# Twelve of twenty query and key heads move from the stage before attention into attention

### Which function is being tuned?

```python
x = x + 0.5 * swiglu(rms_norm(x, ffn1_norm), ...)
h = rms_norm(x, mix_norm)
u = h @ w_in                  # 512 Fourier columns | q 8x64 | k 2x64 | v 2x64
f_out = fourier_mixer(u[..., :512], fnet_w, fnet_b)     # Re(FFT2) over positions and channels, then a linear map
q, k = rms_norm(q, q_norm), rms_norm(k, k_norm)         # per head of 64
q, k = apply_axial_rope(q), apply_axial_rope(k)
a_out = softmax(q k^T / 8) v                            # 8 query heads on 2 key heads, over all 2048 positions
x = x + concat([f_out, a_out]) @ w_out
x = x + 0.5 * swiglu(rms_norm(x, ffn2_norm), ...)
y = rms_norm(x, final_norm)
```

### What was edited?

Eight heads come first: the four key heads and the query heads of block 0. Attention begins after them. The other twelve become filling work of three kinds: J (projection), M (sums of squares), N (partners), one head about every 18.5 units of cost, and the scores of a later query block wait for its own head. To make room, the projection weights, the squares and products, the rotary tables and the second cosine matrix lie elsewhere in memory or are loaded later; P has two buffers. A filling unit is not begun until its bank has been free for two steps, and a step takes less than 2.6 units before it stops. Blocks of output projection left for the time after attention have their squares and the copies of their transposes on ScalarE in place of VectorE. The row of the Fourier product at position 1024 is multiplied as 128 rows in place of one, the others zero.

```diff
+FIRST_HEADS = [(0, 0), (0, 1), (0, 2), (0, 3), (0, 4), (1, 0), (2, 0), (3, 0)]
+LATER_HEADS = [(b, c) for b in range(1, 4) for c in range(1, 5)]
     return {"U": 8, "C": 4, "Z": 4, "W": 8, "T": 8, "O": 4, "J": 8, "M": 1, "N": 1}[kind]    # unit_size
@@ filler
-        out = U(3)[2:] + U(1) + C((0, 1)) + U(2) + [("put", "cs", s, 1), ("put", "ldout", s)] + C((2, 3)) + [("Z",)]
-        out += C((4, 5, 6, 7))
...
+        early = U(3)[2:] + U(1) + C((0, 1)) + U(2) + C((2, 3)) + [("Z",)] + C((4, 5, 6, 7)) + PQ(0)
+        for u in early:
+            if cost >= 18.5 * k and k < 9 and not ready:
+                out.append(J[k])
+                ready = [M[k], N[k]]
+                k += 1
...
+            out.append(u)
+            cost += sum(mm_cost(u, i) for i in range(unit_size(u)))
+            if ready:
+                out.append(ready.pop(0))
+        out += [("put", "cs", s, 1)] + ready
+        out += [J[9], J[10], M[9], N[9], J[11], M[10], N[10], ("put", "ldout", s), ("put", "ldshort", s, 2), M[11], N[11]]
+        out += [("put", "back", s, 0)] + PQ(1) + [("put", "back", s, 1), ("put", "back", s, 2)]
@@ attention
-            while pos < len(items) and credit > 0:
+            while pos < len(items) and credit > 0 and spent < 2.6:
...
                 if k == 0:
+                    if freed[self.ring[self.turn % 2]] + 2 > t:
+                        break
+                    if it[0] in "MN" and done_at[("J" if it[0] == "M" else "M",) + it[1:]] + 2 > t:
+                        break
...
                 if k == unit_size(it):
-                    self.put("ev", s, it)
+                    if it[0] in "JM":
+                        late.append(it)
+                    else:
+                        self.put("ev", s, it)
+                    freed[self.bank[(it, s)]] = t + (it[0] == "J")
+                    done_at[it] = t
...
             if t < 256:
                 self.put("E", s, t)
+            while late:
+                it = late.pop(0)
+                self.put("evA", s, it)
+                if it[0] == "J":
+                    self.put("ev", s, it)
             if t + 2 < 256:
                 self.put("S", s, t + 2)
...
+        left = [it[4] for it in items[pos:] if it[0:2] == ("put", "sq")]
+        self.late |= {(s, T) for T in left if T // 4 * 4 in left}
@@ build
-            order = [(b, c) for b in range(4) for c in range(5)]
-            for j, (b, c) in enumerate(order):
+            for j, (b, c) in enumerate(FIRST_HEADS):
                 self.put("pj", s, b, c)
...
+                for T in {1: (0, 1), 2: (2, 3), 3: (4, 5), 4: (6, 7), 5: (8, 9), 6: (10, 11), 7: (12, 13, 14, 15)}.get(j, ()):
                     self.give(("v", s, T))
                     self.put("vv", s, T)
@@ build_program
+        def copied_by(s, n, T):
+            if n == 2:
+                return "hmA" if (s, T) in plan.late else "hmD"
+            return "hmD" if T % 2 else "hmA"
+        def squared_by(s, n, T):
+            return "sqD" if n == 2 and (s, T) not in plan.late else "sqA"
@@ tensor_program, scores
                 if n == 0:
-                    w.wait_ge(*after("qk", (s, 3, 4)))
+                    w.wait_ge(*after("qk", (s, 3, 0)))
+                elif kc == 0 and qb:
+                    w.wait_ge(*after("qk", (s, qb, c + 1)))
@@ scalar_program
+            def squares(s, b, c):
...
+                act.activation(out=sqb[k % 2], in_=bank(proj_bank(s, b, c)), func=AF.Square).then_inc(*tick("qsq", (s, b, c)))
+            def roots(s, b, c):
...
+                act.activation(out=rs_, in_=bank(sum_bank(s, b, c)), func=AF.Ln, bias=eps[:]).then_inc(*tick("ql", (s, b, c)))
+                w.wait_ge(*after("ql", (s, b, c)))
+                act.activation(out=rs_, in_=rs_, func=AF.Exp, scale=-0.5).then_inc(*tick("qr", (s, b, c)))
...
+                elif kind == "evA":
+                    (squares if tag[2][0] == "J" else roots)(tag[1], *tag[2][1:])
```

More of the change, by code:

```diff
@@ L113, in __init__ @@
         self.head = {}
+        self.late = set()
     def put(self, *tag):
@@ L205, in attention, with fill @@
         done_blocks = [0]
-        def fill():
+        late = []
+        freed = {6: -9, 7: -9}
+        done_at = {}
+        def fill(t):
             nonlocal pos, k, credit
-            while pos < len(items) and credit > 0:
+            spent = 0.0
+            while pos < len(items) and credit > 0 and spent < 2.6:
                 it = items[pos]
@@ L527, in build_program @@
         silub = [view(56 + 2 * j, 2, F32) for j in range(2)]
-        win_q = view(24, 8).rearrange("p (d c f) -> p d c f", d=8, c=4)
+        win_q = view(60, 8).rearrange("p (d c f) -> p d c f", d=8, c=4)
         win_k = view(32, 2).rearrange("p (d f) -> p d f", d=8)
         win_v = view(34, 2).rearrange("p (d f) -> p d f", d=8)
-        sqb = [view(36 + j, 1) for j in range(2)]
-        bb = [view(38 + j, 1) for j in range(2)]
+        sqb = [view(46 + j, 1) for j in range(2)]
+        bb = [view(48 + j, 1) for j in range(2)]
         qT = view(0, 16).rearrange("p (c t) -> p c t", c=4)
@@ L539, in build_program, with table, table_event, proj_bank @@
         ob = [view(44 + j, 1).rearrange("p (j f) -> p j f", j=4) for j in range(2)]
-        pb = view(52, 2, F32)
+        pb = [view(50 + 2 * j, 2, F32) for j in range(2)]
         Vt = view(54, 4.125).rearrange("p (t h f) -> p t h f", t=NT, h=2)
         def temps(s, j):
-            return [xslot(s, 0, 4 * k + 2 * j, 2) for k in range(4)]
-        table = lambda s, b: xslot(s, 4, 4 * (b % 2), 4).rearrange("p (m t) -> p m t", m=2)
+            return [xslot(s, 0, 4 * k + 2 * j, 2) for k in range(2)]
+        def table(s, b, c):
+            at = (0, 8 + 4 * (b - 2)) if c == 0 and b >= 2 else (4, 4 * (b % 2))
+            return xslot(s, *at, 4).rearrange("p (m t) -> p m t", m=2)
+        def table_event(s, b, c):
+            if c == 0 and b >= 2:
+                return "tab%d" % b, (s, "K", b)
+            return "tab%d" % (b % 2), (s, "Q" if c and b >= 2 else "K", b)
+        def proj_bank(s, b, c):
+            return plan.head[(s, b, c)] % 2 if (b, c) in FIRST_HEADS else bank_of[(("J", b, c), s)]
+        def sum_bank(s, b, c):
+            return 2 + plan.head[(s, b, c)] % 2 if (b, c) in FIRST_HEADS else bank_of[(("M", b, c), s)]
+        def turn_bank(s, b, c):
+            return 4 + plan.head[(s, b, c)] % 2 if (b, c) in FIRST_HEADS else bank_of[(("N", b, c), s)]
         win_f = lambda s: xslot(s, 4, 8, 8, BF16).rearrange("p (d f) -> p d f", d=8)
@@ L765, in pool_program @@
                 elif kind == "mx":
[L766 to L772, removed]
+                    rotated(*tag[1:])
+                elif kind == "ev" and tag[2][0] == "N":
+                    rotated(tag[1], *tag[2][1:])
         def tensor_program(pe):
@@ L788, in turn @@
                     w.wait_ge(*after("h", (s, n, T)))
-                    take(b, (copied_by(n, T), (s, n, T)))
+                    take(b, (copied_by(s, n, T), (s, n, T)))
                 bv = bank(b).bitcast(BF16).rearrange("p (c t) -> p c t", c=8)
@@ L820, in values, with project, head_sums, partners @@
                 ins.then_inc(*tick("pv", (s, n)))
+            def project(s, b, c, k):
+                q = proj_bank(s, b, c)
+                if k == 0:
+                    w.wait_ge(*after("winkv", s))
+                    if c:
+                        w.wait_ge(*after("winq", s))
+                    for T in range(4 * b, 4 * b + 4):
+                        w.wait_ge(*after(copied_by(s, "m", T), (s, "m", T)))
+                    take(q, ("qsq", (s, b, c)), ("qa", (s, b, c)))
+                lhs = win_k[:, k, :] if c == 0 else win_q[:, k, c - 1, :]
+                ins = pe.matmul(bank(q), lhsT=lhs, rhs=hm[:, k, b * 512:b * 512 + 512], start=(k == 0), stop=(k == 7))
+                if k == 7:
+                    ins.then_inc(*tick("pj", (s, b, c)))
+            def head_sums(s, b, c):
+                q = sum_bank(s, b, c)
+                w.wait_ge(*after("qsq", (s, b, c)))
+                take(q, ("ql", (s, b, c)))
+                pe.matmul(bank(q), lhsT=onesb, rhs=sqb[plan.head[(s, b, c)] % 2], start=True, stop=True).then_inc(*tick("pe_ss", (s, b, c)))
+            def partners(s, b, c):
+                q = turn_bank(s, b, c)
+                w.wait_ge(*after("qb", (s, b, c)))
+                take(q, ("qd", (s, b, c)))
+                pe.matmul(bank(q), lhsT=perm, rhs=bb[plan.head[(s, b, c)] % 2], start=True, stop=True).then_inc(*tick("pe_pm", (s, b, c)))
             def between(s, unit, k):
@@ L900, in between @@
                     turn(s, 2, unit[1], b, k)
+                elif kind == "J":
+                    project(s, *unit[1:], k)
+                elif kind == "M":
+                    head_sums(s, *unit[1:])
+                elif kind == "N":
+                    partners(s, *unit[1:])
                 elif kind == "O":
@@ L923, in tensor_program @@
```

(72 more changed lines are left out.)

215 lines of the change are left out of this document (94 added, 121 removed).

### Where does the old version spend its time?

One profiled execution on the slowest core, in us unless ns is written; L12 is line 12 of the kernel. 1 busy time (PEld: TensorE's weight loads), 2 busy tenths in 40 slices (PEclk: granted clock), 3 DMA queues, 4 the chain that ended last, 5 costly groups with the idle time before them and its releaser, 6 DMA issues.

```text
span 2810.3 us, 44140 instructions; the slowest of 8 cores (2782.0 to 2810.3 us)
## 1 busy us (share of the span) xinstructions
PE 2620.2 (93%) x15963; PEld 1208.6 (43%) x16248; DVE 1234.3 (44%) x1882; ACT 940.8 (33%) x1255; POOL 139.4 (5%) x197
## 2 busy tenths in 40 slices
PE   5999999898888899999998999998988889999997
PEld 2444444444444444444443444444443444444443
DVE  3544344653223744343555434346532346434336
ACT  2211112467788011111232111125877861111113
POOL 1000000120000000000000000001200000000001
PEclk8999999878999999999998999999999999999999
DMA  9131223022110232113434211232121105022202
GB/s 223 25 60 17 37 46 98 31 70 61 31 61 2 45 83 46 25 22 62 105 80 145 46 22 24 46 98 76 26 61 51 42 2 90 1 46 46 45 1 120
DMA packets 31440, 155.84 MB, mean 55 GB/s; under 512 B 4224, under 2 KB 4608, under 8 KB 22272
## 3 DMA queue, kind: packets, MB, share of 16 engines
q0 software_dynamic: 11504, 77.21, 16.1%
q1 hardware_dynamic: 19728, 75.80, 7.7%
HBM read 200.84 MB, written 29.36 MB: 82 GB/s over the span
## 4 chain that ended last, share of the span: by engine, by line
PE 85%; DVE 5%; issue 5%; ACT 3%; DMA 2%; POOL 0%; DVEq 0%; SPq 0%; ACTq 0%; POOLq 0%
PE pp L967 21%; PE pp L944 20%; PE pp L948 20%; PE pp L818 5%; PE pp L803 5%; PE pp L896 4%; PE pp L981 2%; ACT arena L1094 2%; PE pp L831 2%; PE pp L791 1%; DVE xs L1266 1%; PE pp L939 1%; PE pp L862 1%; DVE hbuf L1225 1%; DMA xs<-x 1%
## 5 line engine op out<-in xcount | busy, mean ns | idle before, releaser
L1049 ACT ACTIVATE arena<-pp 128x512 f32<-128x512 f32 x352 | 209.8, 596 | 1508.7 <-PE pp L944 1463.0
L967 PE MATMUL pp<-arena 128*128 128x512 bf16 (+1 forms) x2754 | 656.3, 385 | 35.3 <-DVE xs L1266 23.0
L944 PE MATMUL pp<-hm,arena 128*128 128x512 bf16 x2627 | 640.6, 384 | 9.5 <-DVE hm L1198 3.8
L948 PE MATMUL pp<-hm,arena 128*128 128x512 bf16 x2639 | 634.1, 380 | 2.6
L1252 DVE TENSOR_TENSOR arena<-pp,arena 128x512 bf16<-128x512 f32 x336 | 232.4, 692 | 898.1 <-PE pp L948 874.7
L1266 DVE SCALAR_TENSOR_TENSOR xs<-pp,xs 128x512 f32<-128x512 f32 x768 | 504.3, 687 | 115.0 <-PE pp L967 73.9
L1094 ACT ACTIVATE arena<-pp 128x1024 bf16<-128x1024 f32 x512 | 503.3, 1028 | 104.4 <-PE pp L803 57.8
L967 PEld LDWEIGHTS pp<-arena 128*128 128x128 bf16 (+1 forms) x2816 | 273.6, 98 | 403.0 <-issue 103.0
L944 PEld LDWEIGHTS pp<-hm,arena 128*128 128x128 bf16 x2688 | 263.5, 99 | 329.1 <-issue 23.3
L948 PEld LDWEIGHTS pp<-hm,arena 128*128 128x128 bf16 x2688 | 264.3, 98 | 321.5 <-issue 7.8
L803 PE MATMUL pp<-arena 64*128 64x512 bf16 x1024 | 204.8, 396 | 24.7 <-ACT arena L1094 11.8
(11 more groups left out here) (90 smaller groups left out, 1024.6 us busy)
## 6 DMA issues: line engine op xcount, KB each, us to landing
arena<-ffn_groups POOLq DMA_DIRECT2D x60, 1024.0 KB, 15.7
xs<-x SPq DMA_DIRECT2D x32, 512.0 KB, 9.0
y<-xs SPq DMA_DIRECT2D x32, 512.0 KB, 3.0
park<-xs SPq DMA_DIRECT2D x24, 512.0 KB, 3.2
xs<-park SPq DMA_DIRECT2D x24, 512.0 KB, 7.1
xs<-csmat SPq DMA_DIRECT2D x4, 2048.0 KB, 15.1
xs<-rope SPq DMA_DIRECT2D x8, 512.0 KB, 5.2
xs<-w_out_rows POOLq DMA_DIRECT2D x2, 2048.0 KB, 19.7
```

The lines of the kernel that those rows point to most:

```text
L944: ins = pe.matmul(bank(q), lhsT=wg[:, d, ci * 128:(ci + 1) * 128], rhs=rhs(d), start=(d == 0), stop=(d == 7))
L948: ins = pe.matmul(bank(q + 1), lhsT=wu[:, d, ci * 128:(ci + 1) * 128], rhs=rhs(d), start=(d == 0), stop=(d == 7))
L967: ins = pe.matmul(bank(b), lhsT=ab[lo:128, ci, cols], rhs=wd[lo:128, ci, dh * 512:(dh + 1) * 512], start=(ci == 0), stop=(ci == n_c - 1))
L1049: act.activation(out=out, in_=bank(k % 2 * 2, 64 if half else 128), func=AF.Silu).then_inc(*tick("silu", tag[1:]))
```

### How fast was the old version?

| | |
|---|---|
| median of 3 runs | 2803.24 us (2799.32 to 2962.75) |
| the profiled execution's own time | 2812.0 us |
| its span, slowest core (6) | 2810.3 us |
| spans of the cores | 2782.0 to 2810.3 us |
| granted TensorE clock, cores 0 to 5 / 6, 7 | 0.979 to 0.981 / 0.968, 0.971 |
| busy: TensorE / VectorE / ScalarE / GpSimd | 2620.2 / 1234.3 / 940.8 / 139.4 us |
| first exponential of attention / last one | 610.9 us (first sequence) / 2293.3 us (second) |

### What was expected?

Where the change acts, TensorE was taken to set the pace. From 2803 us, 28 us of gain (8 clock, 10 idle time, 10 end of attention) against 12 us of ScalarE loss gave 2787 us, range 2752 to 2822.

### Did it help?

New time over old: 1.0057, so slower.

The changed kernel takes 2825.48 us (median of 12 runs; 2809.66 us for the kernel before in as many). The ratio is 1.0057, with a 95% interval of 1.004 to 1.0073: slower by about 16 us. Executions in which one die or both ran at a lower clock are left out of the ratio. The profiled execution took 2819.64 us; its slowest core is core 1, with a span of 2818.1 us.

What follows compares the result with a forecast made beforehand.

Steps and rivals of the forecast that it cites:

- ScalarE's price: Attention: late squares should vanish behind scores two steps ahead, each logarithm and exponential hold TensorE some 0.5 us; 12 us in all.
- The clock of the first stage: Stage of the heads, first sequence only: matmuls moved from a granted clock of 0.78 to full clock gain about 8 us.
- The idle time of the stage of the heads: Stage of the heads: its idle time, 10 us of 87, shrinks with its length, about 5 us gained per sequence.
- removed work at full clock: Twelve heads' projections and small matmuls leaving the first stage for attention: 36 us per sequence at clock 0.78, 28 at full clock.
- The end of attention: End of attention, where filling ran short: filling now covers TensorE's gaps, about 5 us gained per sequence.
- The strongest way to the other side: Attention: each insertion on ScalarE lies wholly on the path, 46 us of loss against 28 of gain, ending near 2821 us.
- The output projections' squares and copies on ScalarE: Tail after attention: late squares and copies on ScalarE should keep the output projections on TensorE's time, worth little.

### Why was the prediction wrong?

The prediction was 2787 us, faster by 16 us; the kernel became slower by 16 us (ratio 1.0057, 1.004 to 1.0073), and its 2825 us lie just outside the range, which ended at 2822 us. The main cause of the measured outcome is the place of the squares and roots (logarithm and exponential) of the twelve moved heads, the late heads, in ScalarE's order: they stand one step of attention too early. With the same work one step later in the order, and two rules of the filling set to match, the kernel took 2784.08 us (ratio 0.9925); with only the two rules changed and the order left, 2820.5 us (1.0061). The place alone is worth about 36 us, which is more than the whole loss.

In what follows an attention has 256 exponentials and is cut in quarters of 64; the tail is what lies between the last exponential and the last output projection. Where nothing else is said, the figures are of the second sequence.

- **ScalarE's price, the step that failed.** The prediction counted 1.9 us of ScalarE work per late head, set it against the room that scores two steps ahead give, and put the loss at nothing for a square and 0.5 us for a pair of roots: 12 us for both sequences. But TensorE's wait for exponentials grew by 20.3 us in one attention, from 6.1 to 26.4 us. The sum charged only the pieces' own time, as if each were ready when ScalarE came to it. It wasn't: ScalarE runs ahead of TensorE's filling, and stood 15.5 us per attention in front of late squares and logarithms; for 14.3 of them the scores of the next exponential were already written. In one place it stood 0.83 us, worked 1.3 us, and TensorE stood 1.94 us. With the pieces one step later these waits of ScalarE are gone, and TensorE's are 14.8 us. The work's own price was probably too low as well: 8.7 us of wait over the 6.1 us are left per attention, 17 us in all, where the prediction had 12. What work and place would each cost without the other is not settled. With the squares left early, the roots one step later made attention 15.5 us longer than no roots at all (306.2 and 290.7 us), as long as the roots themselves take; with both pieces later it took 293.1 us.
- **The clock inside attention, not foreseen.** The prediction let the clock only give. In the third quarter of attention it was 0.98 before and 0.91 after, and right behind a wait for ScalarE it stood at 1.2 GHz. This quarter grew by 17.0 us (73.9 to 90.9): 9.2 us more without a matmul and 7.8 us more with one, of which the lower clock explains up to 6.7 us. With ScalarE's work one step later the clock is 0.96 and the quarter 79.5 us long.
- **The clock of the first stage.** The prediction took the 0.78 of its stretch to be the kernel's and gained 8 us from it. It was that of two cores in one execution: from 520 to 612 us cores 0 to 5 were granted 0.96 to 0.98, cores 6 and 7 0.79 and 0.78, and that execution was 9 us over the median of three. The gain was not there: the same stage of the changed kernel's first sequence had a clock of 0.87 on core 1, against 0.95 before.
- **The idle time of the stage of the heads.** It should have shrunk with the stage's length, by 5 us per sequence. TensorE was without a matmul for 9.6 us of 79.6 before and 10.1 us of 56.3 after, at a clock of 0.96 and 0.89. The likely reason is that eight heads have the same transposes and norms to wait for as twenty; no run tried it. The stage gave 23.3 us, where the prediction's removed work at full clock, 28 us, and its 5 us would have given 33.
- **The end of attention.** The prediction gave it 5 us, since filling would no longer run short. That held: with filling left, the last quarter fell from 69.4 to 67.6 us, and TensorE's time without a matmul there from 7.6 to 1.5 us, while the tail grew by 15.2 us for the work pushed out.
- **The strongest way to the other side** was that ScalarE's pieces lie wholly on the path, 46 us against 28 of gain. Its 2821 us lies 4 us from the result, but by luck: the 28 us of gain were not all there, and it named only the work as the reason, where 11.6 of TensorE's 26.4 us of waits went when the same work merely changed its place.
- **The output projections' squares and copies on ScalarE** were called worth little, rightly; put back on VectorE they made the tail 2.7 us longer (59.5 us), and the kernel took 2818.52 us (ratio 1.0064), no change that the noise lets show.

The mixing of the second sequence grew by 10.5 us (416.9 to 427.4). Of these, 6.0 us are more time without a matmul (42.5 to 48.5) and 4.5 us more time with one (374.4 to 378.9), for the same matmuls.

That the kernel with ScalarE's work one step later came to 2784 us, 3 us from the forecast, doesn't bear the forecast out: its gain of 8 us from the clock and of 10 us from the first stage's idle time never came, and so both sides of the sum were off.

ScalarE waited in its order though a later instruction was ready. The Trainium skill, in "TensorE: Matmul & The Clock Gate", section "Architectural detail: the array is 16× 32×32, not 1× 128×128", states that ScalarE's queue is a strict first-in, first-out one; by that rule nothing may pass a waiting logarithm, and the trace agrees, with 0.83 us idle before one logarithm while the next exponential's scores were done.

### What carries over to other kernels?

When an engine is given side work between the steps of a loop, look not only at whether its busy time has room, but at whether the side work's input is ready when the engine gets there. An engine that runs ahead of the producer must have it placed behind one more step of its own loop: here that one line of order was worth 1.3% of the whole kernel (2820.5 against 2784.08 us), and with it (and the two rules) moving the heads is a gain of 0.75% in place of a loss. And a clock read in one stretch of the slowest core should be compared with the other cores before it is put into a sum.

### What did the runs show of the hardware?

TensorE's clock fell in attention though its longest wait was 2.2 us. In one place TensorE stood 1.94 us for an exponential; the granted clock was 1.00 up to the end of that wait and 0.54 in the 3.7 us behind it, which is nearly all at the lower of its two levels, 1.2 GHz. With 26.4 us of waits for exponentials in the second attention its third quarter had a clock of 0.91; with 14.8 us it had 0.96; the fourth quarter, with 1.5 us in all without a matmul, had 1.00. The Trainium skill, in "TensorE: Matmul & The Clock Gate", section "A second HAM failure mode: psum-queue depth-cycling", tells of a kernel in which frequent small gaps between groups of matmuls made the clock swing between its two levels; this trace agrees, with pairs of scores of 0.59 us behind a wait and 0.39 us elsewhere.
